# Output products of the second part: the high weight against a 512-column pair of high and low halves, the low half added to x by VectorE two units early

## The chip, the cores and the metric

The kernel runs on one core of one Trainium2 chip. The metric is the device time in microseconds (us) of one execution, lower is better.

## What is computed

Two stacks of layers are run one after the other on 256 tokens of width D = 1024 (and, in the first stack, on 256 context tokens). All is float32. The part that the change touches is the second one: the layers from the attention mixer's output on. What matters of the reference:

```python
def hybrid_layer(x, ...):
    x = x + 0.5 * swiglu_2(rmsnorm_2(x, ffn1_norm), ffn1_gate, ffn1_up, ffn1_down)
    z = rmsnorm_2(x, mix_norm) @ w_in
    ...
    y = jnp.concatenate([y_a, y_b, y_c, y_d], axis=-1) @ w_out
    x = x + y
    x = x + 0.5 * swiglu_2(rmsnorm_2(x, ffn2_norm), ffn2_gate, ffn2_up, ffn2_down)
    return x

def swiglu_2(x, w_gate, w_up, w_down):
    return (jax.nn.silu(x @ w_gate) * (x @ w_up)) @ w_down
```

`hybrid_layer` runs twice. D_FF is 2816, so that `w_down` is 2816 x 1024; `w_out` is 1024 x 1024. Ahead of the two hybrid layers stand the output product of an attention mixer and one feed-forward block of the first stack, in which the product is normalised before it is added to x.

## The kernel before, in words

**Data.** x is kept transposed, `xT[128, DC, 512]`: DC = 8 chunks of 128 features, T = 256 tokens in columns 0 to 255. Every weight matrix comes as a stream of *units* of 128 x 1024 float32 (512 KB). SyncE loads unit d into `raw[:, d % 4]` (RING = 4). ScalarE copies it to `w_hi` as fp32r (L382, `split_hi`), which rounds it, and VectorE makes `w_lo = raw - w_hi` (L390, `split_lo`). A stored operand (`h` for inputs and for the mixers' results, `u` for the gated hidden values) is kept as a rounded high part and a low part as well: `h_hi`, `h_lo`, `u_hi`, `u_lo`, separate tensors.

**A tile of products.** `tile` (L407 to L412) multiplies one 128x128 block of a weight unit with one 128x256 block of a stored operand, in three products into the same 256 columns of PSUM: `w_hi` with the high part (L410), `w_hi` with the low part (L411), `w_lo` with the high part (L412). Each product is a weight load and a matmul of 256 columns. A unit is eight tiles, 24 products.

**Stages.** The second part runs by a list, `PLAN`: per feed-forward block `pre2` (square sums, scaling, split of h), `gu` (44 units: gate and up, in_unit), `out` (22 units: the down product), per mixer `mix` (24 units and the small products) and an `out` of 8 units. In `out`, `out_pe` (L731) loops over the units of the product's inner dimension: unit k is multiplied with chunk k of u (or h), and its eight tiles go to the eight PSUM banks, `out_bank(d) = (d + 4) % 8`, of which only columns 0 to 255 are used; the banks gather the sum over all units. There are eight `out` stages: numbers 0 and 1 are followed by `post` (the normalised ones), numbers 2 to 7 by `pre2` or, the last, by `add`. Of these six, four have 22 units (`nk == FC`), two have 8.

**Ends of an out stage.** In the last unit each tile's last matmul raises `y_done`, and VectorE adds that bank to x: `xT = ps * weight + xT`, 128x256, L1610 in `pre2_dve` and L1844 in `add_dve`. ScalarE then squares and scales the chunk, VectorE makes `h_lo` (L1602). Where the next stage is a mixer (followers with `early` false) TensorE also has the square sums (L696, `stat`) between the tiles of the last unit.

**Order on the engines.** Every engine has one queue, written out in order. TensorE before unit j of an out stage waits for `lo_ready` (VectorE has made w_lo of that unit) and `ulo_ready`. ScalarE makes w_hi of a unit once TensorE has ended the unit that was four before it in the ring. VectorE in `out_dve` (L1807 to L1814) does nothing but `split_lo` of units b+2 to b+nk+1, two ahead of the unit that TensorE works on.

## Time and profile before

| | |
|---|---|
| time, median of 3 runs | 2870.54 us (2869.24 to 2872.05) |
| span of the profiled execution, first to last instruction | 2866.6 us |
| PE (TensorE matmul) busy | 2796.4 us, 98% |
| PEld (TensorE weight load) busy | 2684.6 us, 94% |
| DVE (VectorE) busy | 1820.9 us, 64% |
| ACT (ScalarE) busy | 1341.1 us, 47% |
| POOL (GpSimd) busy | 789.2 us, 28% |
| matmuls | 23696 |
| granted TensorE clock, mean | 0.995 |

The profiled execution is known by its span; a run's time holds besides it what lies ahead of the first and behind the last instruction, so 2866.6 us of span stand beside 2869.24 to 2872.05 us of time. A matmul's duration in the trace runs from its start to the modelled end of its last column, and several overlap: how fast the engine goes is read from the distance between two starts, not from a duration.

### The profile page before, as it was taken

The numbers are of one execution on the slowest core, as the hardware profiler recorded it, in microseconds if no ns is written. First come the engines' busy times: TensorE is split into PE (matmuls) and PEld (weight loads), VectorE is DVE, ScalarE is ACT, GpSimd is POOL, SyncE is SP. The second block draws the span as 40 slices with busy tenths as digits, with TensorE's granted clock in tenths as the row PEclk, the third lists the DMA queues.
The fourth block names the chain that finished last, engine by engine and source line by source line (L and its number), as shares of the span: only waits on it lengthen the run. The fifth ranks groups of instructions, "written<-read, shape, count | busy, mean of one in ns | idle before, by whom it ended". The sixth has DMA issues, their size and how long they took to land.

```text
span 2866.6 us, 59491 instructions
## 1 busy us (share of the span) xinstructions
PE 2796.4 (98%) x23696; PEld 2684.6 (94%) x23696; DVE 1820.9 (64%) x2505; ACT 1341.1 (47%) x1872; POOL 789.2 (28%) x768
## 2 busy tenths in 40 slices
PE   6999999999999999999999999999999999999999
PEld 4999999999999999999987898999889999997999
DVE  4655746687647557566466765665876566488664
ACT  3434434444435444344345444445764444377443
POOL 1322411123304214133001330320743223146330
PEclk9999999999999999999999999999999999999999
DMA  8765666575666756766631454555325555541554
GB/s 304 256 243 205 231 232 209 193 248 193 235 233 204 243 202 209 240 201 230 239 104 60 147 183 154 176 193 184 131 82 186 195 174 184 192 156 60 178 183 152
DMA packets 151712, 546.44 MB, mean 191 GB/s; under 512 B 16688, under 2 KB 20576, under 8 KB 151136
## 3 DMA queue, kind: packets, MB, share of 16 engines
q1 hardware_dynamic: 147632, 534.84, 54.9%
q10 hardware_dynamic: 3888, 8.86, 0.9%
q8 instruction: 143, 2.34, 0.3%
q14 instruction: 49, 0.40, 0.0%
HBM read 541.80 MB, written 1.84 MB: 190 GB/s over the span
## 4 chain that ended last, share of the span: by engine, by line
PE 91%; DVE 5%; ACT 1%; issue 1%; ACTq 1%; DMA 0%; SPq 0%; DVEq 0%
PE ps L410 28%; PE ps L412 28%; PE ps L411 28%; PE ps L437 2%; DVE w_lo L390 1%; PE ps L821 1%; PE ps L805 1%; PE ps L794 1%; ACTq L1558 0%; DVE xT L1952 0%; DVE h_lo L1602 0%; DVE xT L1968 0%; PE ps L889 0%; PE ps L696 0%; DVE m L1967 0%
## 5 line engine op out<-in xcount | busy, mean ns | idle before, releaser
L390 DVE TENSOR_TENSOR w_lo<-raw,w_hi 128x1024 fp32r<-128x1024 f32 x874 | 1135.4, 1315 | 634.5 <-ACT w_hi L382 632.1
L410 PE MATMUL ps<-h_hi,w_hi 128*128 128x256 f32 (+1 forms) x4928 | 1405.8, 285 | 24.3 <-DVE h_lo L1602 12.2
L412 PE MATMUL ps<-h_hi,w_lo 128*128 128x256 f32 (+1 forms) x4928 | 1393.8, 283 | 0.0
L411 PE MATMUL ps<-h_lo,w_hi 128*128 128x256 f32 (+1 forms) x4928 | 1388.5, 282 | 0.0
L382 ACT ACTIVATE w_hi<-raw 128x1024 fp32r<-128x1024 f32 x874 | 894.4, 1053 | 515.5 <-PE ps L412 514.5
L410 PEld LDWEIGHTS ps<-h_hi,w_hi 128*128 128x128 f32 x4928 | 929.9, 189 | 45.2 <-issue 25.2
L412 PEld LDWEIGHTS ps<-h_hi,w_lo 128*128 128x128 f32 x4928 | 947.9, 192 | 0.0
L411 PEld LDWEIGHTS ps<-h_lo,w_hi 128*128 128x128 f32 x4928 | 932.2, 189 | 0.8
L2266 POOL CAST u_hi<-ut 128x256 fp32r<-128x256 f32 (+1 forms) x258 | 234.3, 908 | 1370.4 <-DVE ut L1760 787.1
L410 PE MATMUL ps<-u_hi,w_hi 128*128 128x256 f32 (+1 forms) x2064 | 588.4, 285 | 0.2 <-DVE ut L1654 0.2
L411 PE MATMUL ps<-u_lo,w_hi 128*128 128x256 f32 (+1 forms) x2064 | 581.2, 282 | 0.0
L412 PE MATMUL ps<-u_hi,w_lo 128*128 128x256 f32 (+1 forms) x2064 | 577.0, 280 | 0.0
L410 PEld LDWEIGHTS ps<-u_hi,w_hi 128*128 128x128 f32 x2064 | 387.9, 188 | 5.6 <-issue 4.4
L411 PEld LDWEIGHTS ps<-u_lo,w_hi 128*128 128x128 f32 x2064 | 389.9, 189 | 0.4
L412 PEld LDWEIGHTS ps<-u_hi,w_lo 128*128 128x128 f32 x2064 | 390.2, 189 | 0.0
L2268 POOL TENSOR_TENSOR u_lo<-ut,u_hi 128x256 fp32r<-128x256 f32 (+1 forms) x258 | 331.5, 1285 | 29.9 <-POOL u_hi L2266 18.1
L1262 ACT ACTIVATE gt<-ps 128x256 f32<-128x256 f32 x132 | 50.7, 384 | 425.3 <-PE ps L412 425.3
L1760 DVE TENSOR_TENSOR ut<-gt,ps 128x256 f32<-128x256 f32 x132 | 55.3, 419 | 189.2 <-ACT gt L1262 188.3
L1333 ACT ACTIVATE gt<-gt 128x256 f32<-128x256 f32 x88 | 36.8, 418 | 271.7 <-DVE gt L1640 271.7
L2221 POOL TENSOR_TENSOR sqe<-sqe 128x256 f32<-128x256 f32 x30 | 27.6, 945 | 200.9 <-ACT sqe L1177 200.9
L1640 DVE TENSOR_TENSOR gt<-ps,rstd 128x256 f32<-128x256 f32 x110 | 46.4, 422 | 33.3 <-PE ps L412 33.2
L2232 POOL TENSOR_TENSOR sq<-sq,ut 128x256 f32<-128x256 f32 x60 | 59.0, 1002 | 27.5 <-ACT ut L1416 27.5
(317 smaller groups left out, 1761.7 us busy)
## 6 DMA issues: line engine op xcount, KB each, us to landing
raw<-wst SPq DMA_DIRECT2D x874, 512.0 KB, 3.4
modraw<-wmod SPq DMA_DIRECT2D x132, 512.0 KB, 5.3
headraw<-wmod SPq DMA_DIRECT2D x12, 512.0 KB, 10.0
mtab<-mixtabs ACTq DMA_DIRECT2D x2, 1673.5 KB, 7.1
xT<-xin ACTq DMA_DIRECT2D x2, 1024.0 KB, 23.6
atab<-attabs ACTq DMA_DIRECT2D x1, 1024.0 KB, 6.2
out<-xT SPq DMA_DIRECT2D x1, 1024.0 KB, 4.8
skew<-sqb ACTq DMA_DIRECT2D x1, 768.0 KB, 3.3
```

Source lines behind the costliest of these rows:

```text
L382: act.activation(w_hi[:, s, :], raw[:, s, :], ACT.Copy).then_inc(S("hi_ready"), 1)
L390: dve.tensor_tensor(w_lo[:, s, :], raw[:, s, :], w_hi[:, s, :], ALU.subtract).then_inc(S("lo_ready"), 1)
L410: pe.matmul(psum, wh, hi, start=start, stop=False)
L411: pe.matmul(psum, wh, lo, start=False, stop=False)
L412: return pe.matmul(psum, wl, hi, start=False, stop=stop)
L437: mm = pe.matmul(ps[32 * g:32 * g + 2, mod_sum_bank(m), 0:T], cv[:, 2 * q + g // 2, :], mod_tile(m, q)[:, T * g:T * (g + 1)], start=(q == ...
L1262: act.activation(gt[:, k % 2, 0:T], ps[:, k % 2, 0:T], ACT.Silu).then_inc(S("silu_done"), 1)
L1640: dve.tensor_tensor(gt[:, j, 0:T], ps[:, bank, 0:T], rstd[:, 0:T], ALU.mult).then_inc(S("gate_scaled"), 1)
L1760: dve.tensor_tensor(ut[:, k % 2, 0:T], gt[:, k % 2, 0:T], ps[:, k % 2, T:2 * T], ALU.mult).then_inc(S("gated"), 1)
L2232: pool.tensor_tensor(hc[:, n % 2, :], hc[:, n % 2, :], tap(n), ALU.add).then_inc(S("c_tap"), 1)
L2266: pool.tensor_copy(hi[:, k, 0:N], ut[:, par, 0:N]).then_inc(S("uhi_ready"), 1)
L2268: pool.tensor_tensor(lo[:, k, 0:N], ut[:, par, 0:N], hi[:, k, 0:N], ALU.subtract).then_inc(S("ulo_ready"), 1)
```

## The change

`h_hi` and `h_lo` become the two halves of one tensor `h[P, DC, 2, 2T]`, `u_hi` and `u_lo` of `u[P, FC, 2, T]`, `cn_hi` and `cn_lo` of `cn`; z_hi and z_lo likewise. High and low part of one chunk are thereby one moving operand of 2 x 256 columns. Only the six out stages that aren't followed by `post` use it. In all their units but the last two (`left > 2`) a tile is two products: `w_hi` with both halves, 512 columns, into a whole bank (high result in columns 0 to 255, low result in 256 to 511), and `w_lo` with the high half, 256 columns, into columns 0 to 255. In the last two units it is the three products of before, into columns 0 to 255. When the last wide unit (`left == 3`) has ended a pair of banks, VectorE adds their low halves to x (`add_low`, four per stage, 128 x 2 x 256 each); TensorE waits for that (`x_low`) before it writes the bank again in the next unit. The adds of the end wait for `x_low` too.

```diff
-        h_hi = sb("h_hi", [P, DC, 2 * T], F32R)
-        h_lo = sb("h_lo", [P, DC, 2 * T], F32R)
+        h = sb("h", [P, DC, 2, 2 * T], F32R)
+        h_hi, h_lo = h[:, :, 0, :], h[:, :, 1, :]
...
-            u_hi = sb("u_hi", [P, FC, T], F32R, c1)
-            u_lo = sb("u_lo", [P, FC, T], F32R, c1)
+            u = sb("u", [P, FC, 2, T], F32R, c1)
+            u_hi, u_lo = u[:, :, 0, :], u[:, :, 1, :]
...
+        def wide_tile(pe, s, k, bank, both, start, stop):
+
+            wh, wl = w_hi[:, s, P * k:P * (k + 1)], w_lo[:, s, P * k:P * (k + 1)]
+            pe.matmul(ps[:, bank, :].rearrange("p (a t) -> p a t", a=2), wh, both, start=start, stop=False)
+            return pe.matmul(ps[:, bank, 0:T], wl, both[:, 0, :], start=False, stop=stop)
...
+                wide = follower[0] != "post"
+
+                def one(j, i, k, start, stop, left=nk):
                     s = (b + j) % RING
                     pe.wait_ge(S("lo_ready"), b + j + 4 * i + 1)
 
@@
                     for d in range(DC):
                         if start and d == 4:
                             pe.wait_ge(S("gated"), c["hid"])
-                        mm = tile(pe, s, d, ps[:, out_bank(d), 0:N], hi[:, k, 0:N], lo[:, k, 0:N], start, stop)
+                        if wide and left == 2 and d % 2 == 0:
+                            pe.wait_ge(S("x_low"), 4 * (c["out"] - 2) + d // 2 + 1)
+                        if wide and left > 2:
+                            mm = wide_tile(pe, s, d, out_bank(d), both[:, k, :, 0:T], start, left == 3)
+                        else:
+                            mm = tile(pe, s, d, ps[:, out_bank(d), 0:N], both[:, k, :, 0:N], start, stop, wide)
+                        if wide and left == 3 and d in (1, 3, 5):
+                            mm.then_inc(S("y_low"), 1)
...
+            def add_low(c, n, weight):
+
+                if n < 3:
+                    dve.wait_ge(S("y_low"), 3 * (c["out"] - 2) + n + 1)
+                else:
+                    dve.wait_ge(S("unit_done"), c["unit"] + c["nk"] - 2)
+                dve.scalar_tensor_tensor(xT[:, 2 * n:2 * n + 2, 0:T], ps[:, out_bank(2 * n):out_bank(2 * n) + 2, T:2 * T], weight,
+                                         xT[:, 2 * n:2 * n + 2, 0:T], ALU.mult, ALU.add).then_inc(S("x_low"), 1)
+
+            def out_dve(c, follower):
                 b, nk = c["unit"], c["nk"]
-                full = nk // 4 if b + nk + 2 <= UNITS else (nk - 2) // 4
+                full = (nk - 2) // 4
...
                 for k in range(4 * full, nk):
+                    wide = follower[0] != "post" and k == nk - 2
+                    if wide:
+                        weight = follower[1]["weight" if follower[0] == "add" else "update"]
+                        add_low(c, 0, weight)
                     split_lo(dve, b + 2 + k)
+                    if wide:
+                        for n in range(1, 4):
+                            add_low(c, n, weight)
```

How the instructions stand on the engines. TensorE's queue in a wide unit of a 22-unit out stage, before (an entry is engine line, operation, output and inputs, columns):

```order
L410 MATMUL ps<-u_hi,w_hi 128x256 [waits ulo_ready,lo_ready]
L411 MATMUL ps<-u_lo,w_hi 128x256
L412 MATMUL ps<-u_hi,w_lo 128x256
L410 MATMUL ps<-u_hi,w_hi 128x256
L411 MATMUL ps<-u_lo,w_hi 128x256
```

and now, from the end of the last wide unit into the unit behind it (`u` is the joined tensor):

```order
L417 MATMUL ps<-u,w_hi 128x512
L418 MATMUL ps<-u,w_lo 128x256
L410 MATMUL ps<-u,w_hi 128x256 [waits x_low,ulo_ready,lo_ready]
L411 MATMUL ps<-u,w_hi 128x256
L412 MATMUL ps<-u,w_lo 128x256
L410 MATMUL ps<-u,w_hi 128x256
L411 MATMUL ps<-u,w_hi 128x256
L412 MATMUL ps<-u,w_lo 128x256
L410 MATMUL ps<-u,w_hi 128x256 [waits x_low]
```

The wide units have one product less per tile, and the next-to-last unit has four new waits, at tiles 0, 2, 4 and 6.

VectorE's queue at the end of the same stage, before:

```order
L390 TENSOR_TENSOR w_lo<-raw,w_hi 128x1024 [waits hi_ready] x2
L1610 SCALAR_TENSOR_TENSOR xT<-ps,xT 128x256 [waits y_done] x3
L1602 SCALAR_TENSOR_TENSOR h_lo<-xT,vec,h_hi 128x256 [waits h_hi_ready]
L1610 SCALAR_TENSOR_TENSOR xT<-ps,xT 128x256 [waits y_done]
L1602 SCALAR_TENSOR_TENSOR h_lo<-xT,vec,h_hi 128x256 [waits h_hi_ready]
```

and now:

```order
L1830 SCALAR_TENSOR_TENSOR xT<-ps,xT 128x2x256 [waits y_low]
L390 TENSOR_TENSOR w_lo<-raw,w_hi 128x1024 [waits hi_ready]
L1830 SCALAR_TENSOR_TENSOR xT<-ps,xT 128x2x256 [waits y_low] x2
L1830 SCALAR_TENSOR_TENSOR xT<-ps,xT 128x2x256 [waits unit_done]
L390 TENSOR_TENSOR w_lo<-raw,w_hi 128x1024 [waits hi_ready]
L1627 SCALAR_TENSOR_TENSOR xT<-ps,xT 128x256 [waits x_low,y_done]
```

One of the low adds stands ahead of the next-to-last weight split of the stage, three between the last two; the adds of the end (L1610, now L1627) follow as before.

## Rows read from the trace of the kernel before

**Rows 1.** The page: busy time of each engine, TensorE's granted clock in 40 slices.
```profile
PE 2796.4 (98%) x23696; PEld 2684.6 (94%) x23696; DVE 1820.9 (64%) x2505; ACT 1341.1 (47%) x1872; POOL 789.2 (28%) x768
...
PEclk9999999999999999999999999999999999999999
```

**Rows 2.** The page: the chain that ended last, by engine, and by line.
```profile
PE 91%; DVE 5%; ACT 1%; issue 1%; ACTq 1%; DMA 0%; SPq 0%; DVEq 0%
PE ps L410 28%; PE ps L412 28%; PE ps L411 28%; PE ps L437 2%; DVE w_lo L390 1%; PE ps L821 1%; PE ps L805 1%; PE ps L794 1%; ACTq L1558 0%; DVE xT L1952 0%; DVE h_lo L1602 0%; DVE xT L1968 0%; PE ps L889 0%; PE ps L696 0%; DVE m L1967 0%
```

**Rows 3.** Busy us in stretches inside two of the six out stages (count of instructions).
```profile
core 0: us, PE busy (x) PEld busy (x) DVE busy (x) ACT busy (x) POOL busy (x), PEclk, DMA share, GB/s
1928.00:1985.00 57.00, 56.57 (x463) 55.49 (x462) 28.52 (x34) 26.77 (x37) 0.00 (x0) 1.00 0.53 170
2274.00:2330.00 56.00, 56.00 (x473) 55.81 (x472) 28.28 (x34) 27.06 (x37) 4.54 (x6) 1.00 0.51 170
```

**Rows 4.** Timeline of PE in the last out stage: start us, duration us, instruction.
```profile
2800.11 0.28 PE L410 MATMUL ps<-u_hi,w_hi 128*128 128x256 f32 x1
2800.23 0.28 PE L411 MATMUL ps<-u_lo,w_hi 128*128 128x256 f32 x1
2800.35 0.28 PE L412 MATMUL ps<-u_hi,w_lo 128*128 128x256 f32 x1
...
2802.95 0.29 PE L410 MATMUL ps<-u_hi,w_hi 128*128 128x256 f32 x1
```

**Rows 5.** Timeline of PEld, the weight loads, in the same place.
```profile
2800.11 0.19 PEld L411 LDWEIGHTS ps<-u_lo,w_hi 128*128 128x128 f32 x1
2800.23 0.19 PEld L412 LDWEIGHTS ps<-u_hi,w_lo 128*128 128x128 f32 x1
```

**Rows 6.** Timeline of PE in a mixer: eight passes of plain fp32, 256 columns each.
```profile
2069.01 1.89 PE L982 MATMUL ps<-sqd,mtab 128*128 128x256 f32 x8
```

**Rows 7.** Timeline of PEld in the same mixer: the weight loads of those passes.
```profile
2068.90 1.60 PEld L982 LDWEIGHTS ps<-sqd,mtab 128*128 128x128 f32 x8
```

**Rows 8.** Timeline of PE in a mixer: sixteen passes of 64 columns.
```profile
2098.64 2.00 PE L1069 MATMUL ps<-z_lo,PTm 128*128 128x64 f32 x16 [0.34 <-ACT PTm L1531]
```

**Rows 9.** The same two lines of the kernel: duration ns min/median/max, first and last start us.
```profile
L982 PE MATMUL ps<-sqd,mtab x16: 379/379/379, 2069.0 to 2605.4; 128*128 128x256 f32 x16
...
L1069 PE MATMUL ps<-z_lo,PTm x96: 275/275/422, 2093.6 to 2647.5; 128*128 128x64 f32 x96
```

**Rows 10.** Timeline of ACT, two units apart: a gu stage with 258 columns, one with 256.
```profile
1643.16 1.99 ACT L382 ACTIVATE w_hi<-raw 128x1024 fp32r<-128x1024 f32 x2
1648.92 2.00 ACT L382 ACTIVATE w_hi<-raw 128x1024 fp32r<-128x1024 f32 x2
...
1863.33 1.99 ACT L382 ACTIVATE w_hi<-raw 128x1024 fp32r<-128x1024 f32 x2
1868.98 2.00 ACT L382 ACTIVATE w_hi<-raw 128x1024 fp32r<-128x1024 f32 x2
```

**Rows 11.** Timeline of DVE in an 8-unit out stage.
```profile
2123.53 1.23 DVE L390 TENSOR_TENSOR w_lo<-raw,w_hi 128x1024 fp32r<-128x1024 f32 x1 [1.60 <-ACT w_hi L382]
...
2132.01 1.23 DVE L390 TENSOR_TENSOR w_lo<-raw,w_hi 128x1024 fp32r<-128x1024 f32 x1 [1.60 <-ACT w_hi L382]
```

**Rows 12.** Timeline of ACT at the end of a 22-unit out stage.
```profile
2319.36 1.06 ACT L382 ACTIVATE w_hi<-raw 128x1024 fp32r<-128x1024 f32 x1 [1.78 <-PE ps L412]
```

**Rows 13.** Timeline of DVE at the same end.
```profile
2320.46 1.23 DVE L390 TENSOR_TENSOR w_lo<-raw,w_hi 128x1024 fp32r<-128x1024 f32 x1 [1.62 <-ACT w_hi L382]
2322.49 0.78 DVE L1610 SCALAR_TENSOR_TENSOR xT<-ps,xT 128x256 f32<-128x256 f32 x2 [0.81 <-PE ps L412]
```

**Rows 14.** Timeline of DVE in the last stage.
```profile
2858.49 2.90 DVE L1844 SCALAR_TENSOR_TENSOR xT<-ps,xT 128x256 f32<-128x256 f32 x8 [6.55 <-PE ps L412]
```

**Rows 15.** The page: DMA issues, KB each, us from issue to landing.
```profile
raw<-wst SPq DMA_DIRECT2D x874, 512.0 KB, 3.4
```

More of the change, by code:

```diff
@@ L488, in y_at, with in_first @@
             return ps[:, 2 + d // 2, T * (d % 2):T * (d % 2 + 1)]
-        def in_first(pe, d, psum, v, h=None, done="unit_done"):
+        def in_first(pe, d, psum, v, chain=None, done="unit_done"):
             s = d % RING
@@ L495, in in_first, with in_unit @@
             for k in range(DC):
-                if h == 0:
+                if chain == 0:
                     pe.wait_ge(S("chain_h_ready"), k + 1)
-                elif h is not None and k % 4 == 0:
-                    pe.wait_ge(S("chain_h_ready"), DC + 2 * (h - 1) + k // 4 + 1)
-                mm = tile(pe, s, k, psum, h_hi[:, k, r], h_lo[:, k, r], k == 0, k == DC - 1)
+                elif chain is not None and k % 4 == 0:
+                    pe.wait_ge(S("chain_h_ready"), DC + 2 * (chain - 1) + k // 4 + 1)
+                mm = tile(pe, s, k, psum, h[:, k, :, r], k == 0, k == DC - 1)
             mm.then_inc(S(done), 1)
-        def in_unit(pe, d, i, bank, N, step=4, h=None, hi=h_hi, lo=h_lo):
+        def in_unit(pe, d, i, bank, N, step=4, first=None):
             s = d % RING
@@ L508, in in_unit @@
             for k in range(DC):
-                if h is not None:
-                    pe.wait_ge(S("h_ready"), h + k + 1)
-                mm = tile(pe, s, k, ps[:, bank, 0:N], hi[:, k, 0:N], lo[:, k, 0:N], k == 0, k == DC - 1)
+                if first is not None:
+                    pe.wait_ge(S("h_ready"), first + k + 1)
+                mm = tile(pe, s, k, ps[:, bank, 0:N], h[:, k, :, 0:N], k == 0, k == DC - 1)
             mm.then_inc(S("unit_done"), 1)
@@ L706, in first_units @@
             def first_units(c, norm):
-                b, h, N = c["unit"], c["h"] - DC, c["N"] + 2 * c["shift"]
+                b, first, N = c["unit"], c["h"] - DC, c["N"] + 2 * c["shift"]
                 pe.wait_ge(S("lo_ready"), b + 2)
@@ L712, in first_units @@
                 for k in range(DC):
-                    pe.wait_ge(S("h_ready"), h + k + 1)
+                    pe.wait_ge(S("h_ready"), first + k + 1)
                     for n in range(2):
-                        mm = tile(pe, (b + n) % RING, k, ps[:, 4 + n, 0:N], h_hi[:, k, 0:N], h_lo[:, k, 0:N], k == 0, k == DC - 1)
+                        mm = tile(pe, (b + n) % RING, k, ps[:, 4 + n, 0:N], h[:, k, :, 0:N], k == 0, k == DC - 1)
                         if k == DC - 1:
@@ L735, in out_pe @@
                 stats_here = follower[0] == "post" or (follower[0] == "pre2" and not follower[1]["early"])
-                hi, lo = (h_hi, h_lo) if kind in ("attn", "mix") else (u_hi, u_lo)
-                def one(j, i, k, start, stop):
+                both = h if kind in ("attn", "mix") else u
+                wide = follower[0] != "post"
+                def one(j, i, k, start, stop, left=nk):
                     s = (b + j) % RING
@@ L773, in out_pe @@
                 for k in range(first, nk):
-                    one(k, 0, k, False, k == nk - 1)
+                    one(k, 0, k, False, k == nk - 1, nk - k)
             def attn_pe(c):
@@ L932, in mix_pe @@
                             need("m_evac", N_IN, B_R + 1)
-                        in_unit(pe, b + u, 0, u % 3 if u < UQ else (u - 20) % 3, T, h=c["h"] - DC if u == 0 else None)
+                        in_unit(pe, b + u, 0, u % 3 if u < UQ else (u - 20) % 3, T, first=c["h"] - DC if u == 0 else None)
                     if u == 1:
@@ L1843, in add_dve @@
                     wait_y(dve, c, t)
+                    if t % 2 == 0:
+                        dve.wait_ge(S("x_low"), 4 * (c["out"] - 3) + t // 2 + 1)
                     dve.scalar_tensor_tensor(xT[:, t, 0:T], ps[:, out_bank(t), 0:T], c["weight"], xT[:, t, 0:T],
@@ L2195, in _ @@
                 elif kind == "out":
-                    out_dve(c)
+                    out_dve(c, PLAN[n + 1])
                 elif kind == "post":
```

25 lines of the change are left out of this document (13 added, 12 removed).

## The prediction

> **What bounds the kernel now.** I read the page's busy times first. PE is busy 98% of the span, and the granted clock stands at 9 in all forty slices [rows 1]: TensorE runs at its upper level, 2.4 GHz. VectorE is busy 64%, ScalarE 47%. The chain of waits says the same in another way: 91% of it is PE, and 84% are the three products of `tile` in equal parts, L410, L411 and L412 [rows 2]. So a product that is left out, or made cheaper, is worth its price almost wherever it stands, as long as nothing else takes over.
>
> Then the stretches inside the out stages that are changed: PE is busy for 56.57 of 57 and 56.00 of 56 us, VectorE for half of it, ScalarE for half, the DMA engines 51 to 53% [rows 3]. These stages are bound by TensorE from their first unit to their last but one; only in the last unit does VectorE's adding take over.
>
> What bounds TensorE itself there? The timeline has a product every 0.12 us, and the same place in the next unit, 24 products on, is 2802.95 - 2800.11 = 2.84 us away [rows 4]: 0.1183 us per product, 0.355 per tile of three. In an 8-unit stage four units' marks on VectorE are 2132.01 - 2123.53 = 8.48 us for three units, 2.827 us each, 0.3533 per tile [rows 11]. At 2.4 GHz 256 columns are 0.1067 us. So 0.0116 us per product are not columns. The weight load starts with the product before its own (both rows begin at 2800.11 and at 2800.23) and its product starts 0.12 us behind it [rows 4, 5]. Two other kinds of product tell what that 0.118 is:
> - Eight passes of plain fp32 take 1.89 us of which the last one's duration is 0.379: (1.89 - 0.379) / 7 = 0.2158 us apart [rows 6, 9]. Twice 256 columns at 2.4 GHz are 0.2133. So where the array is occupied for 0.213 us, a product costs 0.2158, and its weight load, one for each pass [rows 7], is hidden but for 0.0025.
> - Sixteen passes of 64 columns, which have a quarter of the work, are still (2.00 - 0.275) / 15 = 0.115 us apart [rows 8, 9]. Few columns don't make a product cheaper.
>
> Both fit one picture: a product's distance is the longer of its columns and its weight load of some 0.111 to 0.118 us, and today the weight load is the longer.
>
> **What the change removes.** In a wide tile the products are one of 512 columns and one of 256. The number of columns stays (768), the number of weight loads goes from three to two. How many tiles: four stages with 22 - 2 = 20 wide units and two with 8 - 2 = 6, so 80 and 12 units, 640 and 96 tiles. 736 products and 736 weight loads go.
>
> Price of a wide tile: nothing in the trace has 512 columns of fp32r. I take 0.2158 for it, from the fp32 passes that occupy the array just as long [rows 6], and 0.1183 for the 256 columns behind it, during which the next tile's w_hi is loaded as today [rows 4]: 0.3341. That saves 0.3550 - 0.3341 = 0.0209 in a 22-unit stage and 0.3533 - 0.3341 = 0.0192 in an 8-unit one:
> - 640 x 0.0209 = 13.4 us
> - 96 x 0.0192 = 1.8 us
> - together **15.2 us less**.
>
> Bounds of that price: below, both products cost their columns and little more, 0.2158 + 0.109 = 0.325 per tile, 736 x 0.030 = 22 us less. Above, a 512-column product costs twice what a 256-column one costs, 0.2366, and nothing is saved. A row that warns: in the gu stage with 258 columns two units take 1648.92 - 1643.16 = 5.76 us, with 256 columns 1868.98 - 1863.33 = 5.65 [rows 10], 0.007 us per tile for six more columns, where a time set by weight loads alone wouldn't move. So columns and weight load aren't quite independent; that is the first rival.
>
> A rule of the Trainium skill speaks against the gain. "TensorE: Matmul & The Clock Gate", section "Back-to-back issue gap", gives N/2.4 + 2.5 ns for a warm product of N columns taken by itself; by it three of 256 are 327.5 ns and 512 + 256 are 325, so that 736 tiles would give 1.9 us. The rows differ from it at 256 columns (118 ns, not 109) and agree with it at 0.2158, which is why the gain is looked for in the difference.
>
> **What it adds.** Four adds per stage on VectorE, 128 partitions x 512 elements, one operand in PSUM. 256 elements take 2.90 / 8, about 0.36 back to back and 0.42 alone [rows 14]; a subtraction of 1024 takes 1.23 [rows 13], so about 0.001 per further element: 0.42 + 0.27 = 0.69 us alone, some 0.62 in a row. Bounds: 0.42 (as if 256) and 1.23 (as if 1024). 24 of them are 16 us on an engine that is half idle there. What counts is the place. In the 22-unit stage shown at its end the next-to-last unit starts about 2319.1 and ScalarE's copy runs from 2319.36, VectorE's split from 2320.46 to 2321.69, the first add of the end at 2322.49 [rows 12, 13]. With the change, seen from the start of the last wide unit (2.67 us long): ScalarE 0.26 to 1.32; low add 0 has its banks at 0.83 and runs 0.86 to 1.55; the split 1.5 to 2.7; add 1 to about 3.4, add 2 to 4.0, add 3 to 4.65. TensorE starts the next unit at 2.67 and needs adds 0, 1, 2, 3 at its tiles 0, 2, 4, 6: 2.67, 3.38, 4.09, 4.80. Add 1 comes 0.05 to 0.1 us late, the others in time. Queued behind the waiting tile is everything on TensorE. I take 0.2 us per stage, since an emptied pipe costs something to refill, in five stages (in the last one there are no splits left, and the adds come early): **1.0 us more**. Bounds: 0, and 5 x 0.7 if each add takes 1.23. Behind add 3 VectorE has the last split, 4.6 to 5.8; the first add of the end needs tile 0 of the last unit, which is done at 6.1. Nothing later is late, by 0.3 us.
>
> **At nothing.** The extra waits on TensorE (satisfied ones already stand at each unit's head, without a gap [rows 4]). The layout of h and u: the same bytes in other places. ScalarE and VectorE per unit: 1.06 and 1.23 us of 2.67 instead of 2.84; w_lo is ready two units ahead. DMA: 3.4 us from issue to landing [rows 15], against four units of ring; the share rises from 0.52 to about 0.55 [rows 3]. Without that cover a unit would cost what ScalarE and VectorE take one after the other, 2.3 us, still under 2.67.
>
> **Sum.** -15.2 + 1.0 = -14.2 us. Span 2866.6 - 14.2 = 2852.4; the runs' median stands 3.9 above the profiled span, and the sum taken from the median is 2870.54 - 14.2 = **2856.3**.
>
> **The rivals.**
> - *Columns keep their surcharge.* The 0.0116 us belongs to each product, whatever its length: a 512-column one costs 0.2133 + 0.0116 = 0.225, a wide tile 0.343, and a third of today's surcharges goes, 736 x 0.0116 = 8.5 us, with the waits 7.5 less: 2863.0. For it: [rows 10]. Against it: [rows 6, 9], where the surcharge is 0.0025. Chance 0.24.
> - *Everything hidden.* With room behind the long product the weight loads run ahead and the 256-column one costs 0.109 too: 22 less 1 is 21, 2849.5. Against it: the load starts only with the product before it [rows 4, 5]. Chance 0.09.
> - *No saving.* 0.1183 is simply the pace of 256 fp32r columns, 512 take 0.2366; left are the waits: 2871.5. For it: no row shows 512 columns of fp32r. Against it: [rows 8]. Chance 0.08. (The rule of "TensorE: Matmul & The Clock Gate" in the Trainium skill leads close to this by another way: 2870.5 - 1.9 + 1.0 = 2869.6.)
> - *Slower: the wide product runs at the pace of plain fp32.* The moving operand is now a pair of 256-column halves. If the array took it at the rate of [rows 6], two cycles per column, 512 columns would be 2 x 0.2158 = 0.43 and a tile 0.55: 736 x 0.195 = 143 us more, 3013. It decides from 0.2366 us per wide product upward. For it: only that the form is new. Against it: the type is the same fp32r. Chance 0.04.
> - VectorE's adds hold TensorE for longer than reckoned, up to 3.5 us in all: inside the range of the forecast. The forecast itself: 0.55.
>
> **How the numbers follow.** The predicted time is the likeliest case, 2856.3. Its own bounds run from 2855 (no waits) to 2859 (waits of 3.5). The range takes in the full hiding and the surcharge case: 2848 to 2866. About 0.2% of this kernel, 5.7 us, is what a measurement can tell: faster means below 2864.8, which holds for the forecast, the full hiding and most of the surcharge case: 0.79. The same: the rest of it and most of the no-saving case, 0.15. Slower 0.06.
>
> **What would show it.** In the profile after: 22960 matmuls (23696 - 736). Starts of a 512-column product and of the next 0.216 us apart, of the 256-column one 0.118; w_lo marks inside the wide stages 2.67 us apart instead of 2.84. The new adds near 0.69 us. At the next-to-last unit a gap on PE under 0.3 us released by VectorE, once per stage. I am wrong in the size if the marks are 2.74 apart (surcharge) or 2.60 (all hidden), and in the kind if they stay at 2.84.

## The result, and the profile after

The changed kernel takes 2865.61 us, median of 20 runs (2861.16 to 2869.93); the kernel before, run 20 times beside it, 2868.61 us (2865.96 to 2874.13). The ratio is 0.9985, with a 95% interval of 0.9979 to 0.9991: 2.6 to 6.0 us faster, by its middle 4.3, which is inside 0.2% of no change. The profiled execution's span is 2863.9 us, 2.7 less than that of before. Forecast were 14.2 less.

The page of the changed kernel, to be laid beside [rows 1, 2]: busy times, the chain by line, the two lines of the wide tile.

```profile
PE 2793.8 (98%) x22960; PEld 2650.5 (93%) x22960; DVE 1834.1 (64%) x2529; ACT 1340.9 (47%) x1872; POOL 790.6 (28%) x768
...
PE ps L410 25%; PE ps L412 25%; PE ps L411 25%; PE ps L417 6%; PE ps L418 3%; PE ps L443 2%; DVE w_lo L390 1%; PE ps L836 1%; PE ps L820 1%; PE ps L809 1%; ACTq L1573 0%; DVE xT L1987 0%; DVE h L1617 0%; DVE xT L2003 0%; PE ps L904 0%
...
L417 PE MATMUL ps<-u,w_hi 128*128 (+1 forms) x640 | 224.8, 394 | 0.0
L418 PE MATMUL ps<-u,w_lo 128*128 (+1 forms) x640 | 179.8, 281 | 0.0
```

736 products are gone and 24 adds have come, as forecast, and PE is still busy 98% of the span. So nothing has taken over: the products themselves are dearer than reckoned. PE's timeline inside a wide 22-unit stage shows them:

```profile
2290.17 0.39 PE L417 MATMUL ps<-u,w_hi 128*128 x1
2290.40 0.28 PE L418 MATMUL ps<-u,w_lo 128*128 x1
2290.52 0.40 PE L417 MATMUL ps<-u,w_hi 128*128 x1
...
2292.97 0.39 PE L417 MATMUL ps<-u,w_hi 128*128 x1
```

From a 512-column product to the 256-column one behind it 0.23 us pass, from that to the next 512-column one 0.12; eight tiles take 2292.97 - 2290.17 = 2.80 us, 0.350 each. Before it was 0.355 [rows 4]; the forecast was 0.3341. In an 8-unit stage, where the moving operand is h, the same lines show

```profile
2129.80 0.39 PE L417 MATMUL ps<-h,w_hi 128*128 128x512 f32 x1
...
2130.83 0.39 PE L417 MATMUL ps<-h,w_hi 128*128 128x512 f32 x1
```

1.03 us for three tiles; ScalarE's copies of w_hi in this stage start at 2118.21 and, four units later, at 2129.30: 0.3466 per tile, against 0.3533 [rows 11].

The end of a wide stage on VectorE, to be laid beside [rows 13], with the row of the adds (count, duration ns min/median/max):

```profile
2312.47 1.23 DVE L390 TENSOR_TENSOR w_lo<-raw,w_hi 128x1024 fp32r<-128x1024 f32 x1 [1.57 <-ACT w_hi L382]
2315.26 1.23 DVE L390 TENSOR_TENSOR w_lo<-raw,w_hi 128x1024 fp32r<-128x1024 f32 x1 [1.57 <-ACT w_hi L382]
2317.67 0.69 DVE L1830 SCALAR_TENSOR_TENSOR xT<-ps,xT 128x512 f32<-128x512 f32 x1 [1.18 <-PE ps L418]
2318.28 1.22 DVE L390 TENSOR_TENSOR w_lo<-raw,w_hi 128x1024 fp32r<-128x1024 f32 x1
2319.41 1.88 DVE L1830 SCALAR_TENSOR_TENSOR xT<-ps,xT 128x512 f32<-128x512 f32 x3
...
L1830 DVE SCALAR_TENSOR_TENSOR xT<-ps,xT x24: 680/683/693, 1971.8 to 2852.6; 128x512 f32<-128x512 f32 x24
```

The add takes 0.683 us (forecast 0.69), the order is the forecast one, and the three behind the split end at 2321.29. TensorE's next-to-last unit, which needs them at its tiles 0, 2, 4 and 6, begins at 2319.57 (the first product of its tile 0, and of the next unit's tile 0):

```profile
2319.57 0.28 PE L410 MATMUL ps<-u,w_hi 128*128 128x256 f32 x1
...
2322.42 0.28 PE L410 MATMUL ps<-u,w_hi 128*128 128x256 f32 x1
```

2.85 us for eight tiles, the pace of [rows 4], so there is no gap. The 1.0 us put down for waits is not there.

### The profile page after: what moved, and what is told of

The parts are those of the page before. It is cut to its first block, busy times and chain, and to the rows that moved or that the text cites. A ratio compares the mean times of both kernels' runs of the same rounds, so it can differ in the third digit from the quotient of the medians.

```text
span 2863.9 us, 57973 instructions
## 1 busy us (share of the span) xinstructions
PE 2793.8 (98%) x22960; PEld 2650.5 (93%) x22960; DVE 1834.1 (64%) x2529; ACT 1340.9 (47%) x1872; POOL 790.6 (28%) x768
## 4 chain that ended last, share of the span: by engine, by line
PE 91%; DVE 5%; ACT 1%; issue 1%; ACTq 1%; DMA 0%; SPq 0%; DVEq 0%
PE ps L410 25%; PE ps L412 25%; PE ps L411 25%; PE ps L417 6%; PE ps L418 3%; PE ps L443 2%; DVE w_lo L390 1%; PE ps L836 1%; PE ps L820 1%; PE ps L809 1%; ACTq L1573 0%; DVE xT L1987 0%; DVE h L1617 0%; DVE xT L2003 0%; PE ps L904 0%
## 5 line engine op out<-in xcount | busy, mean ns | idle before, releaser
L410 PE MATMUL ps<-h,w_hi 128*128 128x256 f32 (+1 forms) x4832 | 1378.8, 285 | 22.8 <-DVE h L1617 12.2
L412 PE MATMUL ps<-h,w_lo 128*128 128x256 f32 (+1 forms) x4832 | 1366.9, 283 | 0.0
L411 PE MATMUL ps<-h,w_hi 128*128 128x256 f32 (+1 forms) x4832 | 1361.8, 282 | 0.0
L410 PEld LDWEIGHTS ps<-h,w_hi 128*128 128x128 f32 x4832 | 912.1, 189 | 43.3 <-issue 25.2
L412 PEld LDWEIGHTS ps<-h,w_lo 128*128 128x128 f32 x4832 | 929.8, 192 | 0.0
L411 PEld LDWEIGHTS ps<-h,w_hi 128*128 128x128 f32 x4832 | 914.4, 189 | 0.8
L2301 POOL CAST u<-ut 128x256 fp32r<-128x256 f32 (+1 forms) x258 | 236.5, 917 | 1369.2 <-DVE ut L1777 788.6
L410 PE MATMUL ps<-u,w_hi 128*128 128x256 f32 (+1 forms) x1424 | 407.2, 286 | 0.2 <-DVE ut L1671 0.2
L411 PE MATMUL ps<-u,w_hi 128*128 128x256 f32 (+1 forms) x1424 | 401.0, 282 | 0.0
L412 PE MATMUL ps<-u,w_lo 128*128 128x256 f32 (+1 forms) x1424 | 398.1, 280 | 0.0
L2303 POOL TENSOR_TENSOR u<-ut,u 128x256 fp32r<-128x256 f32 (+1 forms) x258 | 331.4, 1284 | 31.5 <-POOL u L2301 19.7
L410 PEld LDWEIGHTS ps<-u,w_hi 128*128 128x128 f32 x1424 | 267.6, 188 | 5.3 <-issue 4.4
L411 PEld LDWEIGHTS ps<-u,w_hi 128*128 128x128 f32 x1424 | 269.0, 189 | 0.4
L412 PEld LDWEIGHTS ps<-u,w_lo 128*128 128x128 f32 x1424 | 269.2, 189 | 0.0
L417 PEld LDWEIGHTS ps<-u,w_hi 128*128 128x128 f32 x640 | 121.4, 190 | 27.8 <-DVE ut L1674 1.0
```

The lines of the kernel that those rows point to most:

```text
L410: pe.matmul(psum, wh, both[:, 0, :], start=start, stop=False, skip_group_check=goes_on)
L411: pe.matmul(psum, wh, both[:, 1, :], start=False, stop=False, skip_group_check=goes_on)
L412: return pe.matmul(psum, wl, both[:, 0, :], start=False, stop=stop, skip_group_check=goes_on)
L417: pe.matmul(ps[:, bank, :].rearrange("p (a t) -> p a t", a=2), wh, both, start=start, stop=False)
L2301: pool.tensor_copy(hi[:, k, 0:N], ut[:, par, 0:N]).then_inc(S("uhi_ready"), 1)
L2303: pool.tensor_tensor(lo[:, k, 0:N], ut[:, par, 0:N], hi[:, k, 0:N], ALU.subtract).then_inc(S("ulo_ready"), 1)
```

## The experiments

Two theories at the start. **Surcharge:** an fp32r product costs its columns and a fixed addition, whatever its length. **Lost elsewhere:** the merged product is as cheap as forecast, and the layout, the adds or the traffic of the other engines take the gain back.

**Kernels that do one part alone.**

e1_layout keeps the joined tensors and makes no tile wide (the low adds and every wait for them are gone too):

```diff
-                wide = follower[0] != "post"
+                wide = False
```

> The joined tensors alone: no wide tiles, no low adds. Both theories: as the kernel before, within 0.1%, tiles of 0.355 us in 22-unit out stages. If the layout itself gives or costs something, it is seen here: 0.9985 would mean that the whole result is layout.

e2_unmerged keeps all of the change but splits the long product:

```diff
-            pe.matmul(ps[:, bank, :].rearrange("p (a t) -> p a t", a=2), wh, both, start=start, stop=False)
-            return pe.matmul(ps[:, bank, 0:T], wl, both[:, 0, :], start=False, stop=stop)
+            pe.matmul(ps[:, bank, 0:T], wh, both[:, 0, :], start=start, stop=False, skip_group_check=True)
+            pe.matmul(ps[:, bank, T:2 * T], wh, both[:, 1, :], start=False, stop=False, skip_group_check=True)
+            return pe.matmul(ps[:, bank, 0:T], wl, both[:, 0, :], start=False, stop=stop, skip_group_check=True)
```

> As the changed kernel, low halves into their own half bank and all its waits and adds, but the 512-column product split into two of 256. If what was gained comes from the merged product (theories 1 and 2), the wide stages' tiles are 0.355 us again and the run is 3 to 4 us slower than the changed kernel, like the kernel before. If the adds or waits cost something, it is slower than the kernel before by that much: I expect under 1 us, ratio to before 1.000.

e3_no_low keeps the merged products and leaves out `add_low` and all waits for it, those of the adds at the end included; the low products of all but the last two units are thereby missing from x:

```diff
-                        if wide and left == 2 and d % 2 == 0:
-                            pe.wait_ge(S("x_low"), 4 * (c["out"] - 2) + d // 2 + 1)
...
-                    wide = follower[0] != "post" and k == nk - 2
+                    wide = False
```

> As the changed kernel without the low adds and without the waits for them: the low halves of all units but the last two are left out of x. If the adds and waits are free, as the changed trace seems to say, it runs like the changed kernel within 0.5 us (ratio to before 0.9985 to 0.999). If they cost 0.2 us in each of five stages, as predicted, 1 us less than the changed kernel.

| | median us | ratio to before | w_hi marks in a 22-unit out stage, us per unit |
|---|---|---|---|
| e1_layout | 2867.68 | 0.9992 (0.9983 to 1.0001) | 2.84 |
| e2_unmerged | 2869.32 | 0.9998 (0.9989 to 1.0007) | 2.838 |
| e3_no_low | 2867.20 | 0.9987 (0.9978 to 0.9996) | 2.80 |
| after | 2865.61 | 0.9985 (0.9979 to 0.9991) | 2.80 |

The ratios of kernels 3 us apart overlap; the marks don't. ScalarE copies a unit's w_hi when TensorE has left the ring slot, so the distance between two of its starts, called marks here, is what a unit takes TensorE. Those of e2_unmerged, four units apart:

```profile
2280.08 1.06 ACT L382 ACTIVATE w_hi<-raw 128x1024 fp32r<-128x1024 f32 x1 [1.78 <-PE ps L419]
...
2291.43 1.06 ACT L382 ACTIVATE w_hi<-raw 128x1024 fp32r<-128x1024 f32 x1 [1.77 <-PE ps L419]
```

11.35 us; in e3_no_low the same four units take 11.20. Unmerged, with all adds and waits, a unit takes what it took before; merged, without adds and waits, what it takes after. So the whole gain in the stage is the merged product's, and layout, adds and waits cost nothing. "Lost elsewhere" has only the neighbours' traffic left.

**TensorE alone.** m1_columns is a kernel of its own: ScalarE makes fp32r and bf16 operands, then TensorE runs 48 products of each kind with nothing beside it.

> The engine alone, nothing beside it: 120 products to warm up, then rows of 48 products each, fp32r with 512, 256, 384 and 320 columns and 128-column weights; fp32r 512 and 256 columns with 64-column weights; fp32r 256 with 32-column weights; bf16 512 and 256; plain fp32 256; then 48 pairs of 512 and 256 as in a wide tile. The output is not the reference's, the products are of x with itself. Theory 1 (fp32r columns are slower than the clock says, about 0.44 ns each, and a product has about 6 ns besides; the weight load is hidden at 256 columns already): starts 231 ns apart at 512, 175 at 384, 146 at 320, 118 at 256, and the same with weights of 64 and 32 columns. Theory 2 (each weight load takes 10 to 15 ns from the columns that stream beside it): 118 at 256 columns falls to about 113 with 64-column weights and 110 with 32, 231 at 512 to about 223. Theory 3 (my prediction's: 256 columns are set by the weight load, longer ones by their columns): 216 at 512, 163 at 384, and 109 at 256 with narrow weights. bf16: if it is the four bytes of fp32r that make a column slow, bf16 goes at 216 and 109; if not, 231 and 118.

Its timeline of PE, at a granted clock of 1.00. One row is one kind; the distance of two products is the row's time less the last product's own duration (0.39 us for 512 fp32r columns, 0.31 for 320, 0.28 for 256; bf16 0.38 and 0.27; plain fp32 0.38), over the count less one:

```profile
28.58 11.07 PE L60 MATMUL ps<-mv,w 128*128 128x512 f32 x48
39.49 5.92 PE L62 MATMUL ps<-mv,w 128*128 128x256 f32 x48
...
53.57 7.20 PE L66 MATMUL ps<-mv,w 128*128 128x320 f32 x48
60.60 11.21 PE L68 MATMUL ps<-mv,w 128*64 128x512 f32 x48
71.65 5.61 PE L70 MATMUL ps<-mv,w 128*64 128x256 f32 x48
...
82.77 10.31 PE L74 MATMUL ps<-mvb,wb 128*128 128x512 bf16 x47
92.91 5.40 PE L76 MATMUL ps<-mvb,wb 128*128 128x256 bf16 x48
98.15 20.89 PE L78 MATMUL ps<-x 128*128 128x256 f32 x96
```

fp32r (L60, L62, L66; the profile writes it f32): 0.227 us for 512 columns, 0.120 for 256, 0.1466 for 320. At 2.4 GHz their columns are 0.2133, 0.1067 and 0.1333, so each has 0.0133 to 0.0135 on top: the surcharge does not shrink with the length. It is not independent of the weights, though: with weights of 64 columns 256 cost 0.1135 (L70), 0.0065 less, and 512 cost 0.230 (L68), 0.003 more. Bf16 (L74, L76) has 0.2159 and 0.1091, plain fp32 (L78) 0.2159 per pass, as in [rows 6]: a surcharge of 0.0025. So the price that I took from plain fp32 belongs to plain fp32 and bf16, and fp32r has one of its own. The Trainium skill's N/2.4 + 2.5 ns for a product taken by itself ("TensorE: Matmul & The Clock Gate", "Back-to-back issue gap") agrees with the bf16 rows and not with the fp32r rows, 227 against its 215.8.

But the kernel's own pair costs 0.350 with u or 0.3466 with h, where 0.227 + 0.120 is 0.347, and its old tile 0.355, where 3 x 0.120 is 0.360. m2_addresses runs the kernel's tiles alone, then single products with one operand or bank held fixed, and short ones; m3_beside is the same with ScalarE, VectorE and DMAs busy beside it; m4_places moves the operands about.

> The engine alone again; the output is products of x with itself, not the reference's. m1 gave a fixed 13.4 ns besides one cycle per column for every fp32r product with 128-column weights (120.0 at 256, 226.8 at 512), 6.7 with narrow weights, 2.5 in bf16; the kernels have 118.3 at 256 and 231 at 512. This run has, 48 times each: the tile of before with its order (w_hi high, w_hi low, w_lo high, one bank per tile), the wide tile likewise, then 512 columns with one moving operand, with one weight block, into one bank; 256 columns with one moving operand, one weight block, one bank, and with all alternating; 258, 192 and 128 columns. Theory 1 (the surcharge hangs on the product alone): tile 360, wide tile 346.7, a difference of 13.4 as one surcharge, and 226.8 and 120.0 whatever repeats. Theory 2 (the surcharge depends on which weights and data follow one another): the old tile falls to the kernel's 355 or 353, where two products in a row have the same weights, and the wide one rises to the kernel's 350; one of the rows with one weight block or one bank differs from 120.0. 128 columns under either: if loads of 128 columns need about 111 ns, 111 to 120, not 67.

> m2 with ScalarE copying 128x1024 to fp32r, VectorE subtracting 128x1024 and 512 KB loads arriving beside it for the first 70 us or so (old tile, wide tile and the 512-column rows), as in the kernel. Theory 3 (the neighbours' traffic makes the 512-column product 231 and not 226.8): the wide tile is 350 here and 346.7 in m2. Otherwise both are alike within 0.5 ns, and what differs between kernel and engine alone is in the products' order or places.

> The engine alone; the output is products of x with itself, not the reference's. In m1 a wide pair took 346.7 ns, in m2 353.5, with the same two products at other places in SBUF; m3 took the neighbours out of the question. Here a wide pair and the old tile of three are run 16 times each with the low weights 128 to 4224 columns of float32 behind the high ones, and with the moving operand moved by 16 to 4096. Theory 1 (the places of weights and moving operand against each other shift the surcharge): the pair takes different times between 340 and 354 as the places change, the tile of three between 353 and 360. Theory 2 (the places don't matter, m2's pairs were slowed by the change of banks or by accumulating): all rows of pairs are alike within 1 ns.

m2's tile of three took 0.360 and its pair 0.3535; holding a bank, a weight or a moving operand fixed changed nothing (0.227 and 0.120). m3_beside gave every row of m2 again, to the nanosecond; ScalarE, VectorE and the DMAs were busy beside its tiles of three, its pairs and its first row of 512 columns. So traffic of the neighbours is not the cause, and "lost elsewhere" has fallen. m4 gave 0.353 for the pair wherever the operands lay, with one exception: 0.347 where the low weights began 64 bytes off. One row doesn't fit a rule of places: the pairs that end m1 had all operands at multiples of 128 bytes, as m2's had, and went at 0.3467. Short products, m2:

```profile
119.84 5.96 PE L85 MATMUL ps<-mv,w 128*128 128x258 f32 x48
125.64 5.50 PE L87 MATMUL ps<-mv,w 128*128 128x192 f32 x48
130.98 5.49 PE L89 MATMUL ps<-mv,w 128*128 128x128 f32 x48
```

128 and 192 columns cost the same, 0.111: there the weight load sets the pace. At 256 it is 0.120 and at 258 0.121, above that floor, and from there on the time grows by a clock cycle per column (0.1466 at 320, 0.227 at 512): a 256-column product's pace isn't the time of its weight load. That refutes the premise of the forecast. What the surcharge itself is, and which part of it the load has (L70), stays open. (The Trainium skill, "TensorE: Matmul & The Clock Gate", "LDWEIGHTS (loading the stationary operand)", has columns/1.2, 107 ns for 128; the rows have 111.)

e5_order swaps the two products of the wide tile (w_lo with 256 columns first); it was run once:

> The changed kernel with the two products of a wide tile in the other order (w_lo with 256 columns first, then w_hi with 512). If the 512-column product's 231 ns and the 256-column one's 119 belong to the products, a wide tile stays at 350 ns and the stages at 61.9 and 66.1 us. If it is a matter of which load runs beside which product, the pair moves by some ns: each ns is 0.74 us of the kernel.

In three of its four wide 22-unit stages a unit took 2.826 us (marks at 2280.16 and, five units later, 2294.29), 3.3 ns per tile more than in the changed kernel; in the last one 2.80 (marks at 2808.28 and 2822.28), as in the changed kernel. The same four stages of the kernel before, of e2_unmerged and of the changed kernel are alike within each kernel. So in the new order one and the same tile has two prices within one execution, and what the order costs is not shown.

**Places within 128 bytes.** By the sizes of the tensors ahead of them, w_hi begins at byte 50304 of its partition, h (before: h_hi) at 17536, w_lo at 110784, u (u_hi) at 132416: remainders by 128 of 0, 0, 64 and 64, before and after alike. m5_offsets runs the same products with operands begun at other bytes:

> The engine alone; the output is products of x with itself, not the reference's. In m4 a wide pair took 353 ns wherever weights and moving operand stood, except 346.7 where the low weights were shifted by 16 float32 (64 bytes), and the tile of three took 360 with everything at multiples of 128 bytes, while the kernels have 353 and 355 with w_lo (and u) at an odd multiple of 64 bytes. Theory 1 (the surcharge hangs on where an operand begins within 128 bytes): shifting by 16 float32 changes the rows, by 32 it doesn't, the kernels' own combinations (w_hi 0, w_lo 64, moving 0 or 64 bytes) give their 353 and 355 for the tile of three and 347.5 and 350 for the pair, and some other combination may be shorter still. Theory 2 (chance of the phase between the two reads, not of the place): shifts by 4 to 48 float32 give times that follow no rule of 64 or 128 bytes.

```profile
33.44 3.04 PE L54 MATMUL ps<-mv,w 128*128 128x256 f32 x24
...
44.77 2.89 PE L62 MATMUL ps<-mv,w 128*128 128x256 f32 x24
...
50.38 3.00 PE L66 MATMUL ps<-mv,w 128*128 128x256 f32 x24
...
64.67 2.88 PE L76 MATMUL ps<-mv,w 128*128 128x256 f32 x24
...
81.53 3.03 PE L88 MATMUL ps<-mv,w 128*128 128x256 f32 x24
84.40 5.77 PE L90 MATMUL ps<-mv,w 128*128 128x512 f32 x24
```

Both operands at a multiple of 128 bytes (L54): 0.120. Weights 64 bytes off (L62): 0.113. Moving operand 64 bytes off (L76): 0.113. Both 64 bytes off (L88): 0.1195. A 512-column product is the other way round: 0.2337 with the weights 64 bytes off (L90), against 0.227. 128 bytes off (L66) gives 0.118, not 0.120, so the remainder by 128 is not the whole rule. In the kernel's places the same run has 0.3535 for the tile of three with h (the kernel: 0.3533), 0.3465 for the pair with h (0.3466) and 0.350 for the pair with u (1.05 us from one 512-column product to the third behind it), as in the changed kernel. The tile of three with u (0.355) was not run. So three of the kernel's four prices come back with its places.

**The places in the kernel.** e7_u_moved is the changed kernel with 64 bytes ahead of u, which brings u to a multiple of 128; e10_before_u is the same edit in the kernel before:

```diff
+        sb("u_pad", [P, 16])
```

> The changed kernel with everything from u on moved by 64 bytes, so that u begins at a multiple of 128 bytes, as h does, and no longer at an odd multiple of 64. Theory 1 (place within 128 bytes): by the rows of m5 the wide tile of a 22-unit stage goes from 350 to 346.7 or 347.5, as in the 8-unit stages, and the tile of three with u from 355 to 353.4; 640 x 3 ns and 1424 x 1.6 ns, together 4 us faster than the changed kernel. Theory 2 (u's tiles are slower for another reason, as the register address or the other bank each tile): nothing moves.

> The kernel before with everything from u on moved by 64 bytes, as in e7_u_moved, and no merging. Theory 1 (place within 128 bytes): tiles of three with u at 353.4 instead of 355, 22-unit stages at 62.3 instead of 62.6 us, the whole about 3 us faster than the kernel before; beside e7 the merged product is then worth 353.4 - 347 = 6 to 7 ns per tile, one surcharge step, 5 us. Theory 2 (e7's gain had to do with the merged products alone): no change from the kernel before.

e7_u_moved: 2860.42 us, ratio 0.9963 (0.9949 to 0.9977). e10_before_u: 2866.19 us, 0.9990 (0.9981 to 1.0000). The w_hi marks four units apart in the same wide stage, of e7_u_moved and of e10_before_u:

```profile
2280.89 1.06 ACT L383 ACTIVATE w_hi<-raw 128x1024 fp32r<-128x1024 f32 x1 [1.72 <-PE ps L419]
...
2291.98 1.06 ACT L383 ACTIVATE w_hi<-raw 128x1024 fp32r<-128x1024 f32 x1 [1.71 <-PE ps L419]
```

```profile
2279.67 1.06 ACT L383 ACTIVATE w_hi<-raw 128x1024 fp32r<-128x1024 f32 x1 [1.77 <-PE ps L413]
...
2290.97 1.06 ACT L383 ACTIVATE w_hi<-raw 128x1024 fp32r<-128x1024 f32 x1 [1.77 <-PE ps L413]
```

2.7725 us per unit and 2.825: 0.3466 and 0.3531 per tile; the other three of these stages have the same. Where u lies at a multiple of 128 bytes the merging is worth 6.5 ns per tile, where it lies 64 bytes off 4.7 (2.8375 to 2.80 per unit): the pad alone makes the change worth more. The marks give 640 x 3.4 ns = 2.2 us between after and e7_u_moved. The traces show more of it: in the 22-unit stage ahead of a `post`, whose tiles of three the change doesn't touch, the marks are 2.8375 us apart in after (1727.52 and 1738.87, four units) and 2.827 in e7_u_moved (1728.81 and 1737.29, three units), 1.3 ns per tile, and there are 1424 tiles of three with u: 1.9 us, together 4.1. The middles of the two ratios lie 6 us apart, the ends of their intervals 0.6. The interval of e10_before_u reaches 1.0000; its gain rests on the marks.

m6_triples asks why one pad is worth 6.7 ns in m5's single products and nothing in its tiles of three with the weights moved too (0.353):

> The engine alone; the output is products of x with itself, not the reference's. In m5 a row of equal products of 256 columns with weights 64 bytes off the moving operand took 113.3 ns each and not 120, but the tile of three in those places still 117.8 each. This run keeps the weights at 64 bytes and the moving operand at 0 and changes one thing a row: the moving operand's place by 256 to 2048 columns, the weights' by 128 to 4096, then tiles of three without accumulating, with a bank per product, with one moving operand, with one weight block, in the order high, low weight, high. Theory 1 (113.3 wants the same two places again and again; a change of either costs a step of 6.7 ns): single rows 113.3 whatever the distance, tiles with a change of weights or of moving operand above 340. Theory 2 (some distance above 128 bytes matters too): some of the single rows are at 117 to 120, and a tile can be had at 340.

The last row of single products (weights at a multiple of 128 bytes, moving operand 64 bytes off), and the first tiles of three behind it (all weights 64 bytes off, moving operand at a multiple of 128):

```profile
69.25 2.99 PE L80 MATMUL ps<-mv,w 128*128 128x256 f32 x24
72.08 0.28 PE L82 MATMUL ps<-mv,w 128*128 128x256 f32 x1
...
73.11 0.28 PE L82 MATMUL ps<-mv,w 128*128 128x256 f32 x1
```

Here single products with the remainders that had given 0.113 in m5 go at (2.99 - 0.28) / 23 = 0.118, and tiles of three that had given 0.353 in m5 at 0.341 (340.0 ns in the rows of tiles behind them). Distance between the operands, bank, accumulation and the order in the tile made no difference; but a row whose weights walk on from tile to tile, as in the kernel, was back at 0.3535. m5 and m6 ran on different chips, and few of their rows have the very same operands, so these two alone don't tell what chooses between the two paces. The next two kernels do better.

e9_before_w and e8_after_w take this to the kernels: w_hi is moved 64 bytes too, so that all weights lie 64 bytes off and h and u at multiples of 128.

```diff
+        sb("w_pad", [P, 16])
         w_hi = sb("w_hi", [P, RING, D], F32R)
+        sb("w_pad2", [P, 16])
...
+        sb("u_pad", [P, 16])
```

> The kernel before with w_hi, w_lo at odd multiples of 64 bytes and h, u at even ones. Theory 1: the rows of m6 gave 340.0 for this tile of three, those of m5 353.3 at the same places, so that it goes one of two ways: 340 in all stages, some 6900 tiles x 13 to 15 ns, 90 to 100 us faster (2775), or 353.3 as now in the stages with h and 355 to 353.3 with u, 3 us faster. Theory 2 (the kernel's walk through weights and data holds it at the slow pace whatever the places): the second of these.

> The changed kernel with the same places as e9_before_w. If the tile of three goes at 340 there, the wide pair, which took 353.3 in these places in m5, is a loss: 22-unit stages at 62.0 us against 60.1 us in e9, so some 9 us slower than e9_before_w. If the tile of three stays at 353.3, this is the kernel before again within 3 us, the merged product being worth nothing here.

e9_before_w: 2808.93 us (2802.92 to 2812.38), ratio 0.9791 (0.9775 to 0.9807). e8_after_w: 2806.74 us (2805.47 to 2808.11), 0.9781 (0.9765 to 0.9797). Both beat both kernels by some 60 us, fourteen times the change, without an instruction more or less than the kernel that each was made from. Moving u alone gave some 3 us (e10_before_u), so most of it comes with the high weights' place. ScalarE's marks in a gu stage of e9_before_w, to be laid beside the last two of [rows 10]:

```profile
1807.60 1.99 ACT L385 ACTIVATE w_hi<-raw 128x1024 fp32r<-128x1024 f32 x2
1813.04 2.00 ACT L385 ACTIVATE w_hi<-raw 128x1024 fp32r<-128x1024 f32 x2
```

Two units in 5.44 us instead of 5.65: 0.340 per tile instead of 0.353. That holds in all stages with h and 256 columns. With u, whose places have the same remainders, it doesn't hold everywhere. ScalarE's marks in two 22-unit out stages of e9_before_w, six units apart each:

```profile
1880.62 1.06 ACT L385 ACTIVATE w_hi<-raw 128x1024 fp32r<-128x1024 f32 x1 [1.66 <-PE ps L415]
...
1896.94 1.06 ACT L385 ACTIVATE w_hi<-raw 128x1024 fp32r<-128x1024 f32 x1 [1.66 <-PE ps L415]
...
2218.83 1.06 ACT L385 ACTIVATE w_hi<-raw 128x1024 fp32r<-128x1024 f32 x1 [1.79 <-PE ps L415]
...
2235.95 1.06 ACT L385 ACTIVATE w_hi<-raw 128x1024 fp32r<-128x1024 f32 x1 [1.79 <-PE ps L415]
```

16.32 / 6 = 2.72 us per unit, 0.340 per tile, and 17.12 / 6 = 2.853, 0.3567 per tile: the same lines, the same tensors, one execution, a granted clock of 1.00 in both. And in the first part of the kernel the pace changes inside a stage. ScalarE's marks and, between them, 32 products of another kind that TensorE runs there:

```profile
190.57 1.06 ACT L385 ACTIVATE w_hi<-raw 128x1024 fp32r<-128x1024 f32 x1 [1.79 <-PE ps L415]
...
199.13 1.06 ACT L385 ACTIVATE w_hi<-raw 128x1024 fp32r<-128x1024 f32 x1 [1.79 <-PE ps L415]
...
201.82 1.91 PE L440 MATMUL ps<-modraw,cv 128*2 128x256 f32 x32
...
206.75 1.06 ACT L385 ACTIVATE w_hi<-raw 128x1024 fp32r<-128x1024 f32 x1 [3.70 <-PE ps L415]
...
212.19 1.06 ACT L385 ACTIVATE w_hi<-raw 128x1024 fp32r<-128x1024 f32 x1 [1.39 <-PE ps L415]
```

Three units in 8.56 us ahead of them, 2.853 each; two in 5.44 behind them, 2.72 each. All of e9_before_w's tiles with u go this way. They come in 32 stretches of 15 tiles and more without a break; 15 of these stretches are at 0.340 throughout, 17 at 0.3567, and the pace changes only where a break lies between. So at equal places there are two paces, and what ran just before the tiles, or the moment at which they start, chooses between them. By what rule, no run shows.

That decides what the merging is worth here. The four wide 22-unit stages in order, us per tile from the distance of tile starts:

| | first | second | third | fourth |
|---|---|---|---|---|
| e9_before_w, three products | 0.3400 | 0.3567 | 0.3567 | 0.3567 |
| e8_after_w, two products | 0.3467 | 0.3533 | 0.3467 | 0.3467 |

The marks of the fourth, seven units apart, of e9_before_w and of e8_after_w:

```profile
2738.25 1.06 ACT L385 ACTIVATE w_hi<-raw 128x1024 fp32r<-128x1024 f32 x1 [1.79 <-PE ps L415]
...
2758.22 1.06 ACT L385 ACTIVATE w_hi<-raw 128x1024 fp32r<-128x1024 f32 x1 [1.79 <-PE ps L415]
```

```profile
2739.63 1.06 ACT L385 ACTIVATE w_hi<-raw 128x1024 fp32r<-128x1024 f32 x1 [2.02 <-PE ps L421]
...
2759.05 1.06 ACT L385 ACTIVATE w_hi<-raw 128x1024 fp32r<-128x1024 f32 x1 [1.72 <-PE ps L421]
```

19.97 / 7 = 2.853 us per unit unmerged, 19.42 / 7 = 2.774 merged: 79 ns per unit saved in this stage, and 53 lost in the first (0.3400 against 0.3467 for each of eight tiles). With 160 tiles per stage the four add up to 2.7 us saved, and the 96 wide tiles with h, at 0.353 against 0.340, lose 1.3 of them. The two kernels' intervals overlap, so the run time doesn't tell them apart; the 9 us that the expectation of e8_after_w had for its first case did not come, nor did the 90 to 100 us of e9_before_w's.

## Why the prediction was off, step by step

- **What bounds the kernel: right.** PE stays at 98%, and what e2_unmerged gives back in the stage is exactly what the merging had brought.
- **"Today the weight load is the longer": wrong.** This is the step that failed. The weight load's floor is 0.111 us, and a 256-column fp32r product costs 0.113 to 0.120, its columns and a surcharge, as longer ones do. Taking one weight load of three away therefore took away no more than part of a surcharge. 64-column passes at 0.115 [rows 8] lie near that floor, and 0.118 looked like the same number. It wasn't.
- **The price of the wide tile: 0.3341 taken, 0.350 with u and 0.3466 with h measured.** The 256-column half was right (0.119 against 0.1183). The 512-column one, 0.2158 from plain fp32 [rows 6], measured 0.231: 0.0177 above its columns. The term of 640 tiles was 13.4 us and is 640 x 0.0047 = 3.0; the term of 96 was 1.8 and is 96 x 0.0067 = 0.6. Together 3.6 instead of 15.2.
- **Waits of 1.0 us: none.** With the unit at 2.80 instead of 2.67 each add has 0.13 us more, and the 0.05 to 0.1 us by which add 1 was to be late is gone. The adds' size, count and order were right; whether a unit of 2.67 would have had a wait, no run shows.
- **At nothing: right.** Layout, fuller queues and DMA cost nothing that e1_layout and e2_unmerged can show.
- The sum by what was measured is -3.6 us, inside the -2.6 to -6.0 of the ratio. That 2865.61 lies just inside the stated range, 2848 to 2866, is luck: the range reached up so far for a surcharge case at 2863.0, and the kernel before was itself 1.9 us quicker this time. The ratio applied to the median on record, 2870.54, gives 2866.2.
- Two slips in the working, without weight: 736 x 2.5 ns are 1.8 us, not 1.9; and the 0.42 us of a single add is the length of one in the trace (0.425), which [rows 14] doesn't show.
- **The rivals.** "Columns keep their surcharge" was right in kind (m1_columns: 0.0133 at 256, 320 and 512), and its 0.343 per tile still too cheap, since it took the 0.0116 of the 256-column product for the 512-column one, which pays 0.0177 at u's place. The 258 columns of [rows 10], which warned, were to be believed: six columns more wouldn't cost anything if the weight load set the pace. "No saving" had the price almost right (0.2366 against 0.231) but not the sign of what is left. "Everything hidden" (0.325 per tile) and "the pace of plain fp32" (0.43 per wide product) did not come. The Trainium skill's rule N/2.4 + 2.5 ("TensorE: Matmul & The Clock Gate", "Back-to-back issue gap"), by which 1.8 us would be gained in the tiles, came nearer to the 3.6 than the forecast, with another cause: it has a surcharge of 2.5 ns, where this type pays 7 to 20.
- **The signs.** 22960 products came as forecast. The marks 2.80 us apart lie between the 2.74 of the surcharge case and the 2.84 of no saving, a place that none of my cases had.

## What to carry to other kernels

Price a product from rows of its own data type and length; where no row has them, give the case "the pace is simply columns plus a constant" as much chance as the one that promises a gain. A floor and a pace that lie 4% apart are not the same mechanism: look for a row with a little more work (258 columns here) before you decide which one binds. And in a kernel bound by fp32r products, try where the operands begin: three pads of 64 bytes were worth 60 us here, the merging of 736 products 4. Then read more than one stage of the trace: a pace read in one stage of e5_order or e9_before_w was not that of the next.

## What the runs showed of the hardware

- An fp32r product with 128-column weights, at 2.4 GHz and with nothing beside it, costs its columns and 7 to 20 ns: 0.120 us for 256 columns and 0.227 for 512 with both operands at multiples of 128 bytes, 0.113 and 0.2337 with the weights 64 bytes off. Bf16 and a pass of plain fp32 pay 2.5 ns.
- Busy neighbours (m3_beside) don't change it in tiles of three, in pairs and in a row of 512 columns.
- The same tiles in the same places have two paces within one execution: 0.340 and 0.3567 us in the stages with u of e9_before_w, 0.3467 and 0.3533 in the wide ones of e8_after_w, at a granted clock of 1.00. The pace held as long as the tiles followed one another, and changed only where something else had come between. What sets it is open.
- That the places act on the pace is shown by edits of padding alone (e7_u_moved, e9_before_w); how they do it is open, and so is why the 512-column product pays more at u's place than at h's.
